# Instruction orders and buffer turns of a hybrid encoder step laid out anew, on eight cores

**Profile.** The page is one execution under the profiler, slowest core; times in us unless marked ns, Lnnn a source line. Parts: engine busy times, 40 slices in busy tenths (PEclk is TensorE's granted clock), DMA queues, the critical chain, the costliest instruction groups (busy, mean ns, idle before and its releaser), DMA issues.

```text
span 975.6 us, 17437 instructions; the slowest of 8 cores (966.3 to 975.6 us)
## 1 busy us (share of the span) xinstructions
PE 949.1 (97%) x4773; PEld 446.1 (46%) x4773; DVE 783.9 (80%) x1223; ACT 773.5 (79%) x1296; POOL 280.2 (29%) x558
## 2 busy tenths in 40 slices
...
GB/s 213 184 200 262 210 138 182 166 211 236 279 155 173 159 144 254 202 131 214 208 186 200 100 232 204 247 142 143 210 129 239 102 182 165 263 180 247 212 96 114
DMA packets 111072, 183.13 MB, mean 188 GB/s; under 512 B 65281, under 2 KB 69889, under 8 KB 110978
## 3 DMA queue, kind: packets, MB, share of 16 engines
...
q0 software_dynamic: 10224, 18.94, 14.0%
...
q10 hardware_dynamic: 146, 0.27, 0.1%
...
## 4 chain that ended last, share of the span: by engine, by line
PE 83%; DMA 5%; ACT 4%; issue 3%; DVE 2%; POOL 1%; SPq 1%; POOLq 0%; ACTq 0%; DVEq 0%
PE psum L889 55%; PE psum L940 10%; PE psum L931 10%; PE psum L908 3%; PE psum L949 2%; DMA xb<-xp 2%; DMA ring<-win_bf 1%; DMA wi<-w_rg 1%; PE psum L920 1%; DMA xb<-w_ple_gate 1%; DVE wk L1193 1%; POOL stat L1585 1%; ACT wpg L1148 0%; ACT wk L1053 0%; PE psum L899 0%
## 5 line engine op out<-in xcount | busy, mean ns | idle before, releaser
L889 PE MATMUL psum<-ut,ring 128*128 128x512 bf16 x2496 | 564.3, 380 | 4.3 <-DMA ut<-ub 2.7
L889 PEld LDWEIGHTS psum<-ut,ring 128*128 128x128 bf16 x2496 | 243.8, 98 | 297.2 <-issue 9.0
L1193 DVE SCALAR_TENSOR_TENSOR wk<-wk 128x512 f32<-128x512 f32 x231 | 154.0, 683 | 61.7 <-ACT wk L1045 19.6
L1193 DVE SCALAR_TENSOR_TENSOR wk<-xw,cvec,wk 128x512 f32<-128x512 f32 x171 | 124.2, 744 | 23.5 <-ACT wk L1022 18.6
L940 PE MATMUL psum<-wpg,u2t 128*128 128x512 bf16 x512 | 118.9, 379 | 1.4 <-ACT wpg L1148 1.3
L1580 POOL TENSOR_SCALAR stat<-stat 128x1 f32<-128x1 f32 x98 | 43.3, 443 | 264.5 <-ACT wk L1139 109.7
L931 PE MATMUL psum<-wout,mg 128*128 128x512 bf16 x512 | 117.0, 379 | 0.0
L1585 POOL TENSOR_TENSOR stat<-stat,negh 128x1 f32<-128x1 f32 x98 | 75.3, 770 | 8.9
L940 PEld LDWEIGHTS psum<-wpg,u2t 128*128 128x128 bf16 x512 | 49.6, 98 | 61.2 <-issue 2.7
L931 PEld LDWEIGHTS psum<-wout,mg 128*128 128x128 bf16 x512 | 49.5, 98 | 58.9 <-issue 1.2
L889 PE MATMUL psum<-ut,wpg 128*128 128x512 bf16 x304 | 70.2, 379 | 0.3 <-ACT wk L1027 0.3
...
## 6 DMA issues: line engine op xcount, KB each, us to landing
ring<-win_bf SPq DMA_DIRECT2D x150, 512.0 KB, 4.7
xb<-xp SPq DMA_DIRECT2D x64, 512.0 KB, 7.1
yp<-xb SPq DMA_DIRECT2D x31, 512.0 KB, 3.7
ring<-w_in POOLq DMA_DIRECT2D x16, 512.0 KB, 13.3
win_bf<-ring SPq DMA_DIRECT2D x16, 512.0 KB, 10.7
wpg<-w_in POOLq DMA_DIRECT2D x10, 512.0 KB, 12.2
xb<-w_ple_gate SPq DMA_DIRECT2D x8, 512.0 KB, 7.7
win_bf<-wpg SPq DMA_DIRECT2D x6, 512.0 KB, 17.5
```

Source lines behind the costliest of these rows:

```text
L889: ins = e.matmul(bank[:, 0:n], lhsT=w[:, kc, o:o + 128], rhs=ut[:, kc, :], start=(kc == 0), stop=(kc == 7))
L1193: return e.scalar_tensor_tensor(out=out, in0=in0, scalar=scalar, in1=in1, op0=op0, op1=op1)
```

**Timings so far.**

- device time, median of 3 runs: 974.21 us (973.89 to 976.03)
- span of the profiled execution (slowest core): 975.6 us
- spans of the eight cores: 966.3 to 975.6 us
- PE busy: 949.1 us, 97%
- VectorE busy: 783.9 us, 80%
- ScalarE busy: 773.5 us, 79%
- GpSimd busy: 280.2 us, 29%
- chain that ended last, PE share: 83%

**Reference program.**

```python
def mixer_layer(x, p, conv_s, lru_s, pool_s, pos0, ...):
    u = rmsnorm(x, norm_mix)
    xl, gl, xp, gp, ml, mp = jnp.split(u @ w_in, SPLITS, axis=-1)     # 1024 -> 5632 columns
    xc, new_conv = causal_conv(xl, conv_s, conv_w, conv_b)            # width 4
    h, new_lru = rg_lru(xc, lru_s, pos0, w_rg_a, b_rg_a, w_rg_i, b_rg_i, lru_lambda)
    lru_out = h * jax.nn.silu(gl)
    pooled, new_pool = multi_pool(xp, pool_s, pos0)                   # trailing means 2/4/8/16 minus frame
    pg = einsum('btgi,gij->btgj', pooled, w_pool) + b_pool            # 4 groups, 128 -> 256
    pool_out = pg * pool_scale * jax.nn.silu(gp)
    merged = jax.nn.sigmoid(ml) * lru_out + jax.nn.sigmoid(mp) * pool_out
    x = x + merged @ w_out
    gate = jax.nn.sigmoid(rmsnorm(x, norm_ple) @ w_ple_gate)
    return x + gate * (p @ w_ple), new_conv, new_lru, new_pool

def rg_lru(x, h0, pos0, ...):            # 16 blocks of 64 x 64 for the two gates
    log_a = -8 * sigmoid(x @ w_a + b_a) * softplus(-lam)
    a, mult = exp(log_a), sqrt(-expm1(2 * log_a))      # mult = 1 at position 0
    h[t] = a[t] * h[t - 1] + mult[t] * sigmoid(x @ w_i + b_i)[t] * x[t]

y = rmsnorm(mixer_layer(x, ...), final_norm)           # for the prompt and for the running streams
```

**Patch.** Only the two tables change. All five lists of STEPS hold the same steps in another order, and the buffer rows of PLACES are dealt out anew. The start of every list stays as it was. The instructions and the functions that emit them stay the same. The diff is cut to the first changed and last lines of the lists and two of the buffer groups; the lines left out are reorderings of the same sort.

```diff
 STEPS = {
     "pe": """
-        PQ.0.17.2 TP.3.0 TP.3.1 PQ.0.16.3 TP.4.0 PQ.0.17.3 P.0.0 TP.5.0 P.0.1 P.0.8 TP.6.0 P.0.9 P.0.28 P.0.29 TP.7.0
-        P.0.2 P.1.16 P.1.17 GR.0 GR.1 GI.0 GI.1 P.0.3 P.1.0 P.1.1 GR.2 GI.2 P.1.8 P.1.28 GR.8 GI.8 GR.3 GI.3 P.1.2 P.1.9
-        GR.9 GI.9 P.0.10 P.1.29 P.1.3 GR.10 GI.10 P.0.20 P.0.30 P.0.11 P.0.18 GR.11 GI.11 P.0.19 P.1.18 P.0.21 P.0.31
-        P.0.36 P.1.20 P.1.19 P.1.36 P.0.37 PG.0 PG.8 PG.1 P.1.10 P.1.21 P.1.37 PG.9 P.1.30 P.1.11 P.0.4 P.1.31 P.0.5
-        P.0.12 P.0.13 P.1.4 GR.4 GI.4 P.1.5 P.0.22 P.0.32 P.0.23 P.0.33 P.0.38 GR.5 GI.5 PG.2 P.1.22 P.1.38 GR.12 GI.12
...
-        CE.30.1 TQ.32 FK.29.0 FK.30.0 FK.30.1 FK.29.1 CE.29.0 CE.29.1 CO.31.0 CO.31.1 CE.32.0 FK.32.0 FK.32.1 TQ.31
-        CE.32.1 LFK.0 LCE.0 LCE.1 LCE.2 LCE.3 LFK.1""".split(),
+        PQ.0.17.2 TP.3.0 TP.3.1 PQ.0.16.3 TP.4.0 PQ.0.17.3 P.0.0 TP.5.0 P.0.1 P.0.8 TP.6.0 P.0.9 P.0.28 P.0.29
+        TP.7.0 P.0.2 P.1.16 P.1.17 GR.0 GR.1 GI.0 GI.1 P.0.3 P.1.0 P.1.1 GR.2 GI.2 P.1.8 P.1.28 GR.8 GI.8 GR.3
+        GI.3 P.1.2 P.1.9 GI.9 GR.9 P.1.3 P.1.29 P.0.10 GI.10 GR.10 P.0.20 P.0.30 P.0.11 P.0.18 P.0.19 GR.11
+        GI.11 P.0.21 P.1.18 P.0.31 P.0.36 P.1.20 P.1.19 P.1.36 PG.0 PG.1 P.0.37 P.1.21 PG.8 P.1.10 P.1.30 PG.9
+        P.1.37 P.1.11 P.0.4 P.1.31 P.0.5 P.0.13 P.1.4 P.0.12 GI.4 P.0.22 GR.4 P.1.5 P.0.32 P.0.23 P.0.33 P.0.38
...
+        FK.30.0 FK.30.1 CE.29.0 CE.29.1 FK.29.1 CO.31.0 CO.31.1 CE.32.0 FK.32.0 FK.32.1 TQ.31 CE.32.1 LCE.0
+        LCE.1 LCE.2 LFK.0 LCE.3 LFK.1""".split(),
     "act": """
...
-        EX.8 EX.9 XB.10 TM.9 EX.0 TR.10 TI.10 XC.11 XI.11 EX.1 SQA.8 SQA.9 SQA.0 TM.2 XB.11 RT.8 RT.9 RT.0 XPC.2 XPC.3
-        TR.11 TI.11 SQA.1 SG.2 SGP.0 SG.3 SGP.1 TM.3 RT.1 TMP.0 SGP.8 EX.10 EX.11 TMP.8 EX.2 TMP.1 EX.3 SQA.10 SQA.11
-        SQA.2 SQA.3 RT.10 RT.11 RT.2 RT.3 SG.10 SGP.9 TMP.9 TM.10 SG.11 XPC.6 XC.4 XI.4 XPC.7 TM.11 XC.5 XI.5 SG.4 XB.4
...
-        SQ2.32 TC.30.1 TC.29.0 TC.29.1 SQ3.30 SQ3.29 U2.31 SQ2.31 TC.32.0 TC.32.1 LTC.0 LTC.1 SQ3.32 LTC.2 LTC.3 LSQ.0
-        LSQ.1 LYA.0 LST.0""".split(),
+        XC.10 XI.10 SG.9 TR.9 TI.9 EX.9 XB.10 EX.8 EX.0 TI.10 TM.9 XC.11 XI.11 SQA.8 TR.10 EX.1 SQA.9 TM.2 SQA.0
+        XB.11 RT.8 RT.9 XPC.2 RT.0 XPC.3 TR.11 TI.11 SG.3 SG.2 SQA.1 SGP.1 SGP.0 TM.3 RT.1 TMP.0 SGP.8 EX.11
+        EX.10 TMP.8 EX.2 EX.3 TMP.1 SQA.10 SQA.2 SQA.3 SQA.11 RT.10 RT.2 RT.11 RT.3 SG.10 TM.10 SG.11 TMP.9 XI.4
...
+        TC.30.0 SQ2.32 TC.30.1 TC.29.0 TC.29.1 SQ3.30 SQ3.29 U2.31 SQ2.31 TC.32.0 TC.32.1 LTC.0 LTC.1 LTC.2
+        SQ3.32 LTC.3 LSQ.0 LSQ.1 LYA.0 LST.0""".split(),
     "dve": """
...
-        CV1.9 BT.2 CV2.9 CV3.9 TMX.8 BT.8 BT.3 CV1.10 CV2.10 CV3.10 BT.9 TMX.9 BT.10 CV1.11 CV2.11 CV3.11 MU.8 MU.9 RF.0
-        MU.0 SC.0.0 HM.0 BT.11 SC.8.0 TMX.2 HM.8 TMX.3 PS.2.0 RF.1 PS.3.0 MU.1 TMXP.0 SC.1.0 PF.2 WPL HM.1 TMXP.8 MG.0
-        SC.9.0 MA.0 HM.9 MG.8 TMXP.1 MA.8 MG.1 MU.10 MA.1 MU.11 PL.2 PL.3 PLF.2 RF.2 RF.3 PF.3 MU.2 PLF.3 MU.3 TMXP.9
...
-        Y.32.1 LG.0 LG.1 LY.0 LY.1 LG.2 LG.3 LY.2 LY.3 YN.32 LRA LN3.0 LN3.1 LYN.1""".split(),
+        CV3.3 CV2.8 CV3.8 CV1.9 BT.2 CV2.9 CV3.9 TMX.8 BT.8 CV1.10 CV2.10 CV3.10 BT.9 TMX.9 BT.10 CV1.11 BT.3
+        CV2.11 CV3.11 MU.9 MU.8 RF.0 MU.0 SC.0.0 HM.0 BT.11 TMX.2 SC.8.0 PS.2.0 HM.8 PS.3.0 TMX.3 RF.1 WPL MU.1
+        TMXP.0 SC.1.0 MG.0 TMXP.8 SC.9.0 MG.8 HM.9 PF.2 MA.8 MA.0 TMXP.1 MG.1 PL.3 HM.1 MA.1 PL.2 MU.11 RF.2
...
+        LG.0 LG.1 LY.0 LY.1 LG.2 LG.3 LY.2 LY.3 YN.32 LRA LN3.0 LN3.1 LYN.1""".split(),
     "pool": """
...
-        H.1 HT.1 LW.0.6 LW.0.7 LW.0.8 PH.5 PH.2 H.2 HT.2 LW.0.9 PST.5 H.3 HT.3 H.8 HT.8 LW.0.10 H.9 HT.9 PH.3 H.10 HT.10
-        LW.0.11 LW.0.12 H.11 LW.0.13 HT.11 LP.0 LP.1 HS.0 HS.8 LW.0.16 HS.1 PST.2 PST.3 PH.6 PH.7 HS.9 LW.0.14 LW.0.17
-        LW.0.15 H.4 HT.4 LW.0.18 HS.2 HS.3 PST.6 H.5 LW.0.20 HS.10 HS.11 HT.5 PST.7 H.12 H.13 HT.12 HT.13 H.6 HT.6
-        LW.0.19 LW.0.21 H.7 HT.7 LWO.0 HS.4 HS.5 LWO.1 LWO.2 LWO.4 LWO.3 LWO.6 LWE.1 LWO.5 HS.12 HS.13 H.14 H.15 RA.8.0
...
+        RA.7.0 HT.0 RA.7.1 PH.4 H.1 HT.1 LW.0.6 LW.0.7 LW.0.8 PH.5 PH.2 H.2 HT.2 H.3 H.9 PST.5 PH.3 H.8 HT.3
+        HT.8 LW.0.9 HT.9 LP.1 H.5 H.11 H.10 LW.0.10 LW.0.13 LW.0.12 HS.0 PH.6 LW.0.11 HS.1 PH.7 HS.8 LW.0.14
+        HS.9 LW.0.17 PST.2 HT.10 H.4 LP.0 PST.3 HT.4 LW.0.18 HS.2 HT.11 LW.0.15 HT.5 H.13 HS.10 LW.0.20 LW.0.16
+        H.12 HS.3 HT.12 HT.13 PST.7 H.7 H.6 HS.11 LW.0.19 LW.0.21 PST.6 HT.7 LWO.0 LWO.2 HS.5 H.15 LWO.4 LWO.3
...
     "sp": """
...
-        LX.0 LX.1 LX.2 LX.3 LX.4 LCV LX.5 LX.6 LX.7 WB.0.4 WB.0.5 WB.0.6 WB.0.7 WB.0.8 LWP LPS WB.0.9 WB.0.10 LC.0 LC.1
-        WB.0.11 WB.0.12 WB.0.13 LX.9 LX.8 WB.0.16 WB.0.14 WB.0.17 WB.0.15 WB.0.18 LX.10 WB.0.20 WB.0.19 WB.0.21 LX.11
-        LG3 LWG.0 LWG.1 TURN.9 TURN.8 TURN.10 LWG.2 LWG.3 LWG.4 LWG.5 TURN.11 TURN2.1 LC.2 TURN2.0 LWG.6 LWG.7 LW.1.4
-        WB.1.0 LW.1.5 TURN2.2 WB.1.1 LX.12 ST.1 LW.1.6 WB.1.2 LC.7 LX.13 LW.1.7 WB.1.3 LC.3 LW.1.8 LW.1.9 TURN.12 LC.4
-        TURN.13 LW.1.10 LW.1.11 TURN2.3 ST.0 ST.2 LW.1.12 LW.1.13 LW.1.14 LW.1.16 LC.5 LX.14 LC.6 LW.1.15 TURN2.5
-        TURN2.4 LW.1.20 ST.3 LW.1.17 TURN.14 LX.15 LW.1.21 LW.1.18 TURN2.7 TURN.15 ST.4 LW.1.19 TURN2.6 LW.2.0 LC.8
...
+        LX.0 LX.1 LX.2 LX.3 LX.4 LCV LX.5 LX.6 LX.7 WB.0.4 WB.0.5 WB.0.6 WB.0.9 LC.0 LPS WB.0.8 LWP WB.0.12
+        WB.0.7 WB.0.10 LC.1 WB.0.13 LX.9 LX.11 WB.0.17 WB.0.18 WB.0.14 WB.0.11 WB.0.15 WB.0.16 LX.10 WB.0.20
+        LX.8 WB.0.19 WB.0.21 LG3 LWG.2 TURN.9 TURN.8 LWG.1 TURN.10 LWG.0 LWG.3 LWG.5 LWG.4 TURN.11 LC.2 LWG.6
+        TURN2.0 LWG.7 TURN2.1 WB.1.0 LX.12 WB.1.1 TURN2.2 LX.13 WB.1.2 LW.1.5 LW.1.4 LW.1.6 WB.1.3 ST.1 LW.1.7
+        LW.1.8 LW.1.9 LC.3 LW.1.10 LC.7 ST.2 ST.0 TURN2.3 LW.1.11 LW.1.13 LC.5 TURN.13 LC.4 TURN.12 LX.14
+        LW.1.14 LW.1.15 LW.1.12 TURN2.5 TURN2.4 LX.15 LW.1.17 LW.1.16 LW.1.18 TURN.14 LC.6 ST.3 TURN2.7 LW.1.20
...
     "xb": (
-        "x.0 x.6 x.9 xg.1 xg.5 x.12 y.4 x.17 y.11 y.13 y.17 x.30 y.24 y.30",
-        "x.1 x.7 x.8 xg.0 xg.4 xg.7 x.13 y.5 x.20 x.21 x.26 x.28 y.22 y.28",
-        "x.2 xw.0 x.10 xg.2 xg.3 xg.6 y.7 y.9 x.23 x.25 y.18 x.31 x.32 y.27",
-        "x.3 xw.1 x.11 y.2 y.6 x.19 x.22 y.14 x.24 y.19 x.29 y.23 y.29",
-        "x.4 y.0 x.14 x.15 x.16 y.10 y.15 x.27 y.20 y.26 y.31",
-        "x.5 y.1 y.3 y.8 x.18 y.12 y.16 y.21 y.25 y.32",
+        "x.0 x.6 x.8 xg.2 xg.3 xg.6 y.3 y.8 y.11 x.21 x.26 y.21 y.23 y.29",
+        "x.1 x.7 y.0 y.4 x.20 y.17 x.29 y.32",
+        "x.2 x.10 xg.0 xg.4 xg.7 x.13 x.14 x.15 x.16 x.18 y.12 x.25 y.18 x.30 x.31 y.26 y.30",
+        "x.3 xw.0 x.9 xg.1 xg.5 x.12 y.5 x.19 x.23 y.13 x.24 x.28 y.20 x.32 y.25 y.28",
+        "x.4 xw.1 x.11 y.2 y.6 x.17 y.10 y.14 y.16 y.19 y.24 y.27",
+        "x.5 y.1 y.7 y.9 x.22 y.15 x.27 y.22 y.31",
...
     "mg": (
-        "mg.0 mg.2 mg.4 mg.6",
-        "mg.1 mg.3 mg.5 mg.7",
+        "mg.0 mg.2 mg.5 mg.7",
+        "mg.1 mg.3 mg.4 mg.6",
...
```

More of the change, by code:

```diff
@@ L42 @@
[L42 to L46, removed]
@@ new lines @@
+        P.5.10 P.5.21 GR.43 GI.43 GI.42 GR.42 P.5.18 CE.16.0 CE.16.1 P.5.19 P.5.30 CO.17.0 CO.17.1 CO.18.0
+        CO.18.1 P.5.11 PG.40 P.5.5 P.5.36 PG.41 P.5.31 P.5.4 P.5.37 P.5.12 P.5.23 P.5.13 P.5.22 GR.44 GI.44
+        CE.17.0 FK.17.0 GR.45 CE.17.1 FK.17.1 P.5.6 GI.45 P.5.7 CE.18.0 P.5.14 CE.18.1 FK.18.0 FK.18.1 P.5.32
+        P.5.33 GR.46 P.5.38 GI.46 P.5.15 P.5.39 PG.42 GI.47 GR.47 CO.19.0 FK.19.0 PG.43 FK.19.1 CO.19.1 P.5.24
+        P.5.25 P.5.34 P.5.40 P.6.16 PG.44 P.5.35 CE.19.0 CE.19.1 P.5.41 FK.20.0 P.5.26 P.6.17 P.5.27 PG.45
@@ L329 @@
-        "w.0.0 w.0.9 w.0.16 wg.0",
+        """w.0.4 w.0.13 w.0.19 w.1.2 w.1.8 w.1.13 w.1.15 w.1.20 w.2.2 w.2.5 w.2.7 w.2.17 w.2.20 w.3.5
+           w.3.10 w.3.18 w.3.20 w.4.5 w.4.12 w.4.19 w.5.2 w.5.3 w.5.8 w.5.12 w.5.20 w.6.2 w.7.1 w.7.2
+           w.6.9 w.7.8 w.6.15 w.7.10 w.7.14 w.6.19 w.7.18""",
+        """w.0.5 w.0.16 w.1.3 w.1.10 w.1.12 w.1.21 w.2.8 w.2.13 w.2.21 w.3.2 w.3.6 w.3.7 w.3.13 w.4.0
+           w.3.21 w.4.6 w.4.13 w.4.16 w.5.0 w.5.6 w.5.13 w.5.16 w.5.19 w.6.0 w.6.5 w.7.4 w.7.6 w.7.7
+           w.6.14 w.7.13 w.6.18 w.7.17""",
@@ new lines @@
+        """w.0.6 w.0.18 w.1.1 w.1.6 w.1.16 w.2.0 w.2.10 w.2.15 w.2.16 w.3.1 w.3.8 w.3.14 w.3.19 w.4.3
+           w.4.7 w.4.10 w.4.14 w.4.20 w.5.7 w.5.10 w.5.21 w.6.4 w.7.3 w.6.8 w.6.10 w.6.13 w.6.17 w.6.20
+           w.7.21""",
+        """w.0.7 w.0.14 w.0.21 w.1.4 w.1.7 w.1.11 w.1.17 w.2.1 w.2.3 w.2.9 w.2.12 w.2.14 w.2.18 w.3.0
+           w.3.9 w.3.11 w.3.16 w.3.17 w.4.2 w.4.8 w.4.15 w.4.18 w.5.1 w.5.4 w.5.9 w.5.14 w.5.18 w.6.1
+           w.7.0 w.6.6 w.7.5 w.6.12 w.7.12 w.7.15 w.6.21 w.7.19""",
@@ L330 @@
+        """w.0.8 w.0.15 w.1.0 w.1.5 w.1.9 w.1.14 w.1.18 w.1.19 w.2.4 w.2.6 w.2.11 w.2.19 w.3.4 w.3.3
+           w.3.12 w.3.15 w.4.1 w.4.4 w.4.9 w.4.11 w.4.17 w.4.21 w.5.5 w.5.11 w.5.15 w.5.17 w.6.3 w.6.7
+           w.6.11 w.7.9 w.7.11 w.6.16 w.7.16 w.7.20""",
+        "w.0.0 w.0.9 w.0.11 wg.0",
         "w.0.1 w.0.10 w.0.20 wg.1",
-        "w.0.2 w.0.11 wg.2",
+        "w.0.2 w.0.17 wg.2",
```

(78 more changed lines are left out.)

676 lines of the change are left out of this document (314 added, 362 removed), and 23 rows, old and new, of the table PLACES.

**Forecast.** TensorE was taken to bound the kernel, busy for 949.1 of 975.6 us on the slowest core. The terms summed as 974.2 - 3.5 + 1 = 971.7 us, with 966.0 to 978.0 us in 8 cases of 10.

**Effect.** Change in run time: +1.2%.

| | before | after |
|---|---|---|
| device time, median | 974.21 us | 988.27 us |
| range of the runs | 973.89 to 977.06 | 983.16 to 991.62 |
| ratio after / before | | 1.0125 (1.0091 to 1.016) |
| span of the profiled execution (slowest core) | 975.6 us (core 5) | 983.7 us (core 2) |
| mean span of the eight cores | 970.3 us | 975.4 us |

The kernel became 1.25% slower. The median of 988.27 us is that of five runs, one of which, at 1139.93 us with one die at a lower clock, is left out of the range and of the ratio; the median of the other four is 986.75 us. The work of TensorE, VectorE and ScalarE is unchanged; what grew is waiting, and very unevenly over the cores. The profiled execution's own time is 985.22 us. Two rows of the view of the cores after the change, with span and mean granted clock, show the two cores that stand out.

A forecast was written before the change was run, and what follows sets the result against it.

The forecast's parts named there:

- TensorE bounds, and its work stays: Slowest core: TensorE is busy for 949.1 of 975.6 us; no instruction is removed, so only its idle time can move.
- the two are hidden: ScalarE's table loads, 1283 ns each: a few more or fewer stay hidden, as ScalarE is busy for 79% of the span.
- The idle middle: TensorE's idle time at 25 to 60, 160 to 300 and 600 to 750 us: 7.3 us, half won, some 3.5 us.
- 1 us is lost elsewhere: Every list is dealt out anew, so a few late transfers of the new order cost about 1 us.
- waits for a turned block (2.7 us) and for streamed weights (1.5 us): TensorE's transfer waits in the idle middle; the new SyncE list and buffer turns can take most of them away.
- The way to the slower side: First-pass weight loads behind more GpSimd copies: TensorE waits some 6 us more before 100 us, 978 us; slower overall: 0.27.

The follow-up runs named there:

- the cures: Changed kernel with SyncE's stretch of gate loads and turns in the old order (1.0047), only the second gate load ahead (1.0035), or one casting load later (1.0026).

**Why the prediction was wrong.**

**The measured outcome.** The change made the kernel 1.25% slower (ratio 1.0125, 1.0091 to 1.016; medians 974.21 and 988.27 us), because it pushed three streams of transfers closer together at 165 to 205 us. SyncE's list starts the loads of the gate weights 4.9 us later than before in the mean of the cores, so that the first leaves 2.6 us ahead of the turned blocks (DMA transposes) instead of 5.7 us. It puts the second of these loads between two turned blocks. And a casting weight load of GpSimd goes out 1.7 us after the first turned block instead of 4.2 us. On the slowest core the transfers then drop to 38 GB/s for 10 us, a 256 KB casting load lands after 18 us instead of 4 to 8 us, TensorE stands still for some 10 us, and its granted clock is at half for a while behind that, which cost an estimated 2.5 us more. The kernel before has the same streams at work side by side too, and moves 210 GB/s on that core meanwhile (175 to 185 us), so their overlap as such is not the cause. Only two of eight cores were hit hard in the profiled execution, but the slowest core sets the time.

**How that is shown.** Each of two parties taken out of the pile alone removes most of the loss: with only the second gate load put ahead of the turns the changed kernel took 1.0035 of the time before, and with only one casting load held back until the turn was issued, 1.0026. In the other direction, the kernel before with just the late first load and the second load between the turns took 1.0099. That is from two runs, but the stall itself shows in the trace: at 160 to 300 us TensorE was idle for up to 15.3 us on a core. The load between the turns does not do it by itself: alone, it gave the kernel before 1.0013, with an interval that includes no change. The late first load alone was not put into the kernel before. In the changed kernel it is not needed for most of the loss: with the first load early again, but the second still between the turns, the time was 1.0082 (1.0052 to 1.0111). The two kernels with an early first load and a load between the turns, 1.0013 and 1.0082, differ among other things in the casting load, 3.7 and 1.7 us after the first turned block.

**What was not the cause.** In the trace of the changed kernel the largest wait, 9.8 us, stands at the embedding product, which now comes earlier in TensorE's list. It is where the wait shows, not why it is there: moved back, the changed kernel stayed at 1.0111, with a wait of 8.6 us for a turned block on one core instead; moved forward in the kernel before, it cost nothing (1.0000). The new turns of the buffers are not needed either: the kernel before with its old buffers stalled after the two edits of its transfers (1.0099).

**The steps of the prediction, one by one.**

- *TensorE bounds, and its work stays.* Right: 949.1 us busy before and 947.6 us after on the slowest cores. ScalarE stays at 773.6 us with 78 table loads instead of 76; that the two are hidden, as forecast, was not measured apart.
- *The idle middle, 7.3 us in three stretches, is half won (3.5 us), and 1 us is lost elsewhere.* This is the step that failed, in both of its terms. The gain hardly came: on the slowest cores the stretches at 25 to 60 us and at 600 to 750 us won 0.58 and 0.80 us, but in the mean of the eight cores the first won 0.37 us and the other lost 0.50 us. The stretch at 160 to 300 us, with the largest share of the hoped-for gain, lost: its idle time went from 4.07 to 11.89 us on the slowest core, and from 0.74 to 4.61 us in the mean of the eight. The 1 us set down for new late transfers was the term that was mis-sized: on the slowest core it is about 10 us of standing still and an estimated 2.5 us through the lower clock.
- *Why it was mis-sized.* The forecast counted on waits for a turned block (2.7 us) and for streamed weights (1.5 us), read on the slowest core. On the slowest core after the change they are 0.5 and 0.3 us, but over the eight cores together they grew, from 2.7 to 7.4 us and from 6.4 to 11.0 us: the new order did not take them away. The forecast took each wait by itself, as something that a new order shortens or lengthens a little. It did not look at which transfers the new SyncE list brings into the same microseconds, though the kernel shows it: the step that releases the gate load now standing first in SyncE's list was meant for the third one. Reading the slowest core alone also made the gain look larger than it was: before, the stretch at 160 to 300 us had 0.0 to 0.7 us of idle time on seven of eight cores, so there was hardly anything to win there.
- *The way to the slower side: weight loads of the first pass land late, TensorE waits some 6 us more before 100 us, 978 us.* The time did come out on that side, above the range, but not that way: the mean idle time at 60 to 160 us stayed at 0.5 us, and the weight loads of the first pass landed after 10.5 us instead of 13.3 us (medians on the slowest cores).

**What stays open.** With any of the cures the kernel is still 0.26% to 0.47% slower than before. In the run with the second gate load moved ahead, the mean span is 971.9 us against 969.1 us of the kernel before at that time, and about 1.2 us of that is idle time left in the same stretch (1.89 us against 0.74 us in the traces); which of the many other moves brings it was not separated. The ratios compare each run with the kernel before at the same time: it took 973.8 to 975.0 us in all cases but the last two (both edits together, and the casting load held back), where it took 979.38 us, so these two ratios are less certain against the others than their intervals say. The idle time in the stretch, 6.2 and 1.45 us in the mean of the cores against 0.74 us before and 4.61 us after the change, points the same way. Why the packets take so much longer in the closer order, and why different cores are hit in different executions, no run here tells.
